# Building the one-hot rows of a PEER gate map for four tokens per VectorE instruction

## The chip, the cores and the metric

One core of one Trainium2 chip runs one program. The metric is the device time of one execution in microseconds (us). The span in the profile is the time from the first to the last instruction of the execution that the profiler recorded.

## What is computed

The reference is one decoder layer for 512 prompt tokens and 8 sample tokens (520 tokens, width 2048): norms, differential attention, a state-space branch, cross attention, and at the end a PEER feed-forward part. Only the last part is touched. For each token and each of 8 heads it takes the best 16 of 128x128 product keys, and sums the chosen experts with gates:

```
sv, si = lax.top_k(s, P_TOPK)
cand = sv[..., 0, :, None] + sv[..., 1, None, :]
cid = si[..., 0, :, None] * P_NKEYS + si[..., 1, None, :]
fs, fi = lax.top_k(cand.reshape(...), P_TOPK)
eid = jnp.take_along_axis(cid.reshape(...), fi, axis=-1)
g = jax.nn.softmax(fs, axis=-1)
act = jax.nn.gelu(jnp.einsum('td,thkd->thk', tb, u_tab[eid]), approximate=False)
return jnp.einsum('thk,thkd->td', g * act, v_tab[eid])
```

Each token so has 128 chosen experts (8 heads x 16), each with a high index (0 to 127), a low index (0 to 127) and a gate.

## The kernel before

The kernel splits the tokens of the PEER part in two. For the first 256 tokens it **gathers**: per token, GpSimd (the POOL queue) issues an indirect DMA of 128 rows of `peer_u` (L1777), and VectorE takes their products with the token (L1746, `row_dve`); later the same with `peer_v` (L1754). There are 512 such gathers, `ROWS`, over four buffers (`row(s)`), and gather s waits until VectorE has used gather s-4. For the other 264 tokens (`TD`) it goes **through all experts**: the whole `up` table streams through TensorE (L1792, `up_pe`), the result goes through Gelu (L1803) and is multiplied with a map of gates (L1812), and then the whole `down` table streams through TensorE (L1827).

The map of gates for these 264 tokens is made in a stage of its own, the **gate stage**. For a token, `gates_dve` makes two 128x128 tiles from the row `iota` (0 to 127 along the free axis): `low`, one where the iota equals the low index of the expert in this partition, and `high`, the gate where the iota equals the high index. TensorE multiplies the two (`gates_pe`, L1880), which gives the 128x128 map of that token. The work goes in groups of four tokens, NQ = 66 groups:

- VectorE: L1871 (`low`) and L1872 (`high`) for each of the four tokens, eight instructions; the last one raises `s_hot`.
- TensorE: waits for `s_hot`, four products (eight weight loads and eight matmuls in the profile, since fp32 goes in two passes), raises `s_gm` (shown as `s_osum`, whose semaphore it shares).
- ScalarE: copies the four maps out (L1894) and every fourth group issues a store to DRAM (L1897).

The tiles `hots` are in two buffers. `hold(dve, s_gm, q - 1)` at the start of group q makes VectorE wait until TensorE has finished group q-2.

The order on VectorE is written by hand in `experts_dve`: three groups, then two gather rows (`U_IN_GATES`), then three groups again, 22 times. I call these five pieces a triple. On TensorE twelve `up` tiles come before the stage, the other experts' work behind it. Behind the last group ScalarE stores the last part of the map, SyncE loads it back (L1919, L1921), and only then, in its queue, come the next `up` tiles (L1907).

`Order` is a helper: `o.step(ins)` lets the instruction raise a semaphore and makes VectorE wait for it, `o.last(ins)` lets it raise the semaphore without a wait.

Of the kernel before, what the change touches and what calls it, by code (L numbers as in the profile page):

```python
# [16 lines left out]
ALU = mybir.AluOpType  # L17
# [3 lines left out]
P = 128  # L21
# [38 lines left out]
def stream_places():  # L60

    places, tile, loads, uses = {}, 0, [0] * RING, [0, 0]
    for name, runs, slots, pairs in STREAM:
# [7 lines left out]
        else:  # L71
            for p in pairs:
# [12 lines left out]
              iota=P)  # L85
# [14 lines left out]
def hold(eng, sem, value):  # L100

    if isinstance(value, int) and value <= 0:
        return
    eng.wait_ge(sem, value)
# [44 lines left out]
def decoder_step(nc, a):  # L149
    ctx = ExitStack()  # L150
    with ctx:
# [3 lines left out]
        def sem(name):  # L155
            return ctx.enter_context(nc.semaphore(name))
# [22 lines left out]
        def carve(at, *shape, of=None):  # L179
            n = int(np.prod(shape))  # L180
            v = (arena if of is None else of)[:, at:at + n]
            if len(shape) == 2:
                v = v.rearrange("p (a b) -> p a b", b=shape[1])
            elif len(shape) == 3:
                v = v.rearrange("p (a b c) -> p a b c", b=shape[1], c=shape[2])
            return v, at + n
# [4 lines left out]
        def co(name, rows=P):  # L191
            return con[0:rows, CONST_AT[name][0]:CONST_AT[name][1]]
# [1279 lines left out]
        hots, _ = carve(at, 4, 4 * P)  # L1472
# [22 lines left out]
        flat, at = carve(at, 3, TD)  # L1495
# [56 lines left out]
        s_qz, s_pk, s_hot, s_s8, s_picked3, s_xd = (sem(n) for n in ("s_qz", "s_pk", "s_hot", "s_s8", "s_picked3", "s_xd"))  # L1552
# [88 lines left out]
        def block_keys(dve, o, b, hd, src):  # L1641

            k = slice(hd * TOPK, (hd + 1) * TOPK)
            best_keys(dve, o, P, src, fsum[:, b, k], fa[:, b, k], fb[:, b, k],
                      sid[:, b, hd * 2 * TOPK:(hd + 1) * 2 * TOPK])
# [42 lines left out]
        def pick_dve(dve, o, k, b, dst):  # L1688

            per = lambda v: v.rearrange("p (h k) -> p h k", k=TOPK)  # L1690
            fs, g = per(fsum[:, b, :]), per(gw[:, b, :])
            dve.tensor_tensor(g, fs, fs[:, :, 0:1].broadcast_to([P, PH, TOPK]), ALU.subtract).then_inc(s_oh, 1)
            one4 = one.rearrange("p (h k) n -> p h k n", k=TOPK)
            for c, f in enumerate((fa, fb)):
                o.step(dve.tensor_tensor(one, f[:, b, :][:, :, None].broadcast_to([P, P, TOPK]),
                                         co("iota")[:, None, 0:TOPK].broadcast_to([P, P, TOPK]), ALU.is_equal))
                si = sid[:, b, :].rearrange("p (h n) -> p h n", n=2 * TOPK)[:, :, c * TOPK:(c + 1) * TOPK]
                o.step(dve.tensor_tensor(one4, one4, si[:, :, None, :].broadcast_to([P, PH, TOPK, TOPK]), ALU.mult))
                o.step(dve.tensor_reduce(dst[:, c, :], one, AX_X, ALU.add))
            if b < 2:  # L1700
                dve.scalar_tensor_tensor(out=eid[:, b, :], in0=dst[:, 0, :], scalar=float(PK), in1=dst[:, 1, :],
                                         op0=ALU.mult, op1=ALU.add).then_inc(s_eid, 1)
            dve.wait_ge(s_ge, k + 1)
            o.step(dve.tensor_reduce(gtmp[:, 0, :], g, AX_X, ALU.add))
            o.step(dve.reciprocal(gtmp[:, 1, :], gtmp[:, 0, :]))
            o.step(dve.tensor_tensor(g, g, gtmp[:, 1, :][:, :, None].broadcast_to([P, PH, TOPK]), ALU.mult))
            if b >= 2:
                dve.sem_inc(s_pk, 1)  # L1708
# [5 lines left out]
        def pick8_dve(dve, o, k):  # L1714
            r = slice(0, 8 * TS)
            g = sel8[r, 2, :]
            dve.tensor_scalar(g, fsum8[r], fsum8[r, 0:1], None, ALU.subtract).then_inc(s_oh, 1)
            for c, f in enumerate((fa8, fb8)):
                o.step(dve.tensor_tensor(one8, f[r][:, :, None].broadcast_to([8 * TS, TOPK, TOPK]),
                                         co("iota")[r, None, 0:TOPK].broadcast_to([8 * TS, TOPK, TOPK]), ALU.is_equal))  # L1720
                o.step(dve.tensor_tensor(one8, one8, sid8[r, c * TOPK:(c + 1) * TOPK][:, None, :]
                                         .broadcast_to([8 * TS, TOPK, TOPK]), ALU.mult))
                o.step(dve.tensor_reduce(sel8[r, c, :], one8, AX_X, ALU.add))
            dve.wait_ge(s_ge, k + 1)
            o.step(dve.tensor_reduce(gtmp[r, 0, 0:1], g, AX_X, ALU.add))
            o.step(dve.reciprocal(gtmp[r, 1, 0:1], gtmp[r, 0, 0:1]))
            o.step(dve.tensor_scalar(g, g, gtmp[r, 1, 0:1], None, ALU.mult))
            dve.sem_inc(s_s8, 1)
# [28 lines left out]
        def rows_dve(dve, o, s0, s1):  # L1757
            for s in range(s0, s1):
                row_dve(dve, o, s)
# [45 lines left out]
        def gate_dve(dve, o, j):  # L1805

            r, k = j // EG, j % EG
            dve.wait_ge(s_gl, j + 1)
            if k == 0:
                dve.wait_ge(s_gt[r % 2], 32 * (r // 2 + 1))  # L1810
            w = wt[:, j % (2 * EG), 0:2 * P].rearrange("p (b t) -> p b t", t=16)
            dve.tensor_tensor(w, w, gate[r % 2].rearrange("p (b n) -> p b n", n=P)[:, :, k * 16:(k + 1) * 16],  # L1812
                              ALU.mult).then_inc(s_w, 1)
            if k == EG - 1:
                s = r % 2 * EG
                w = wt[:, s:s + EG, 2 * P:TD]
                dve.tensor_tensor(w, w, gts[:, r % 2, :].rearrange("p (j t) -> p j t", t=TS), ALU.mult).then_inc(s_w, 1)
# [42 lines left out]
            act.activation(flat[:, :, 2 * P:TD], ptr[:, 3 * P:3 * P + 3 * TS].rearrange("p (i n) -> p i n", n=TS),  # L1860
                           ACT.Copy).then_inc(s_trc, 1)

        def gates_dve(dve, q):

            if q == 0:
                dve.wait_ge(s_trc, 3)
            hold(dve, s_gm, q - 1)
            low, high = hots[:, q % 2 * 2, :], hots[:, q % 2 * 2 + 1, :]
            for i in range(4):
                t = 4 * q + i  # L1870
                dve.tensor_scalar(low[:, i * P:(i + 1) * P], co("iota"), flat[:, 1, t:t + 1], None, ALU.is_equal)  # L1871
                m = dve.tensor_scalar(high[:, i * P:(i + 1) * P], co("iota"), flat[:, 0, t:t + 1], flat[:, 2, t:t + 1],  # L1872
                                      ALU.is_equal, ALU.mult)
            m.then_inc(s_hot, 1)

        def gates_pe(pe, q):
            pe.wait_ge(s_hot, q + 1)
# [124 lines left out]
        def experts_dve(dve, o):  # L2002
            pick_dve(dve, o, 0, 0, sel[:, 0:2, :])
            done = 0
            for hd in range(PH):
                o.settle()
                o.enter()
                block_keys(dve, o, 3, hd, lambda c: later3[:, hd, c * PK:(c + 1) * PK])
                rows_dve(dve, o, done, done + U_IN_PICKS)
                done += U_IN_PICKS  # L2010
            dve.sem_inc(s_picked3, 1)
            o.settle()
            o.enter()
            r = slice(0, 8 * TS)
            best_keys(dve, o, 8 * TS, lambda c: near8[r, c, :], fsum8[r], fa8[r], fb8[r], sid8[r])
            dve.wait_ge(s_used, done)
            pick_dve(dve, o, 1, 2, sel[:, 2:4, :])
            pick_dve(dve, o, 2, 3, sel[:, 4:6, :])
            pick8_dve(dve, o, 3)
            for q in range(NQ):  # L2020
                gates_dve(dve, q)
                if q % 3 == 2:
                    rows_dve(dve, o, done, done + U_IN_GATES)
                    done += U_IN_GATES
            for j in range(2 * EG):
                gate_dve(dve, o, j)
            for st in range(STEPS):
                if st % EG == 0:
                    o.settle()
                    o.enter()  # L2030
                middle = (done + rows_by(st)) // 2
                rows_dve(dve, o, done, middle)
                if st:
                    down_dve(dve, 2 * st - 2)
                    down_dve(dve, 2 * st - 1)
                if EG <= st < STEPS - EG:
                    gate_dve(dve, o, st + EG)
                if EG <= st < 2 * EG:
                    if st == EG:
                        dve.wait_ge(s_gm, NQ)  # L2040
                    block_keys(dve, o, 1, st - EG, lambda c: later1[:, st - EG, c * PK:(c + 1) * PK])
                if st == 2 * EG:
                    dve.wait_ge(s_used, middle)
                    pick_dve(dve, o, 4, 1, sel[:, 0:2, :])
                rows_dve(dve, o, middle, rows_by(st))
                done = rows_by(st)
            down_dve(dve, 2 * STEPS - 2)
            down_dve(dve, 2 * STEPS - 1)
# [315 lines left out]
```

## Time and profile before

| What | Value |
|---|---|
| Runs of the kernel before | 4054.94, 4057.95, 4066.22 us, median 4057.95 us |
| The profiled execution: own time | 4054.11 us |
| The profiled execution: span | 4052.6 us |
| TensorE busy / VectorE busy / POOL busy | 87% / 60% / 27% of the span |
| The gate stage (first L1871 to last L1872) | 2031.67 to 2258.9 us |
| Chain that ended last: TensorE / VectorE / DMA | 71% / 17% / 5% |
| Mean granted clock of TensorE | 0.922 of full speed |

An instruction's "us" is the time from its start to its end in the record. Two neighbours on one engine can overlap in these records, so the sum of durations and the time that a row of instructions takes are two different numbers; the start of one to the start of the next is called the pitch below.

### The profile page before, as it was taken

To read this page: it belongs to the slowest core of one execution; us is meant where nothing else is said; L and a number is where in the kernel's file an instruction comes from. 1 tells how busy PE (TensorE), PEld (TensorE's weight loads), DVE (VectorE), ACT (ScalarE), POOL (GpSimd) and SP (SyncE) were. 2 spreads that over 40 slices of the span, in tenths; PEclk is the share of its full clock that TensorE was granted. 3 is DMA by queue.
4 is the path that set the end of the run, shared out by engine and by line. 5 is a ranking of instruction groups with operands and counts; after the bars stand their busy time and mean duration, and the time that the engine had idled before them with its cause. 6 is when DMAs were issued, how large, how long until landed. Compare 5 with 4: busy or idle time off the path is not lost.

```text
span 4052.6 us, 41054 instructions
## 1 busy us (share of the span) xinstructions
PE 3513.3 (87%) x15709; PEld 2890.9 (71%) x15709; DVE 2421.4 (60%) x3966; ACT 451.0 (11%) x782; POOL 1084.6 (27%) x641
## 2 busy tenths in 40 slices
PE   8999899998999979860045799999999999999997
PEld 6777576665888767750044688888888888888885
DVE  4444425656224346879999579655555555555557
ACT  2222212222001210200023100000000000000000
POOL 0000001111000000056433233444444444444443
PEclk9999898998999879985566899999999999999998
DMA  3121213444322311398567799999999999999999
GB/s 130 63 73 57 69 52 115 152 141 157 122 78 102 119 55 47 135 395 330 218 228 280 260 387 359 404 388 388 390 401 399 390 381 388 391 388 387 383 370 370
DMA packets 197935, 1007.23 MB, mean 249 GB/s; under 512 B 21058, under 2 KB 54098, under 8 KB 101522
## 3 DMA queue, kind: packets, MB, share of 16 engines
q0 software_dynamic: 89616, 593.91, 37.8%
q1 hardware_dynamic: 105458, 393.85, 25.6%
q10 hardware_dynamic: 2704, 17.32, 1.0%
q8 instruction: 105, 1.72, 0.2%
q14 instruction: 52, 0.43, 0.0%
HBM read 971.14 MB, written 33.85 MB: 248 GB/s over the span
## 4 chain that ended last, share of the span: by engine, by line
PE 71%; DVE 17%; DMA 5%; POOL 3%; issue 3%; ACT 1%; SPq 0%; ACTq 0%; DVEq 0%; another core or an unknown queue 0%; POOLq 0%
PE pj L310 23%; PE pj L1827 19%; PE pst L1792 18%; DVE arena L1746 3%; POOL x L1777 3%; DMA x<-in_peer_u,arena 2%; DMA x<-in_peer_v,arena 2%; PE pj L1444 1%; PE pst L934 1%; DVE h L1754 1%; DVE arena L1872 1%; DVE arena L1002 1%; DVE arena L1003 1%; DVE arena L1871 1%; PE pj L307 1%
## 5 line engine op out<-in xcount | busy, mean ns | idle before, releaser
L1792 PE MATMUL pst<-mix,ring 128*128 128x264 f32 x4096 | 939.3, 388 | 22.8 <-DMA ring<-in_up 22.8
L1827 PE MATMUL pj<-arena,ring 128*128 128x264 f32 x4096 | 937.0, 388 | 13.7 <-DVE h L1839 12.6
L1792 PEld LDWEIGHTS pst<-mix,ring 128*128 128x128 f32 x4096 | 783.0, 191 | 160.4 <-DMA ring<-in_up 26.1
L1827 PEld LDWEIGHTS pj<-arena,ring 128*128 128x128 f32 x4096 | 782.0, 191 | 150.3 <-issue 15.2
L310 PE MATMUL pj<-h,ring 128*128 128x260 f32 x3584 | 835.5, 391 | 20.3 <-DVE h L277 11.6
L310 PEld LDWEIGHTS pj<-h,ring 128*128 128x128 f32 x3584 | 683.4, 193 | 164.4 <-issue 49.9
L1777 POOL DMA_INDIRECT x<-in_peer_u,arena x256 | 514.7, 2010 | 775.0 <-DVE arena L1746 562.3
L1777 POOL DMA_INDIRECT x<-in_peer_v,arena x256 | 491.8, 1921 | 694.7 <-DVE h L1754 587.5
L1754 DVE SCALAR_TENSOR_TENSOR h<-x,arena,h 128x2048 f32<-128x2048 f32 x256 | 601.4, 2349 | 52.5 <-DMA x<-in_peer_v,arena 36.6
L1746 DVE CUSTOM_DVE_ANT_0 arena<-x,mix 128x2048 f32<-128x2048 f32 x256 | 586.2, 2290 | 56.9 <-DMA x<-in_peer_u,arena 36.4
L1803 ACT ACTIVATE arena<-pst 128x264 f32<-128x264 f32 x128 | 49.9, 390 | 1708.9 <-PE pst L1792 1708.9
L310 PE MATMUL pj<-mix,ring 128*128 128x260 f32 x1024 | 224.8, 383 | 1.4 <-DVE mix L1157 1.4
L310 PEld LDWEIGHTS pj<-mix,ring 128*128 128x128 f32 x1024 | 194.5, 190 | 31.4 <-issue 1.8
L1812 DVE TENSOR_TENSOR arena<-arena,h 128x256 f32<-128x256 f32 x64 | 26.7, 424 | 301.5 <-ACT arena L1803 300.1
L1812 DVE TENSOR_TENSOR arena<-arena,mix 128x256 f32<-128x256 f32 x64 | 26.5, 423 | 290.4 <-ACT arena L1803 278.2
L1846 PE MATMUL ptr<-con,arena 128*128 128x128 f32 x3 | 0.9, 440 | 208.4 <-DVEq L1708 208.4
L1846 PEld LDWEIGHTS ptr<-con,arena 128*128 128x128 f32 x3 | 0.5, 212 | 208.8 <-DVEq L1708 208.8
L283 DVE TENSOR_TENSOR x<-pj,x 128x520 f32<-128x520 f32 (+1 forms) x32 | 22.4, 699 | 183.1 <-PE pj L310 159.5
L594 POOL DMA_DIRECT2D out_k_out<-arena x8 | 4.5, 565 | 455.9 <-DVE arena L566 455.9
L1880 PE MATMUL pov<-arena 128*128 128x128 f32 x264 | 61.4, 406 | 57.2 <-DVE arena L1872 57.2
L1839 DVE TENSOR_TENSOR h<-pj,h 128x264 f32<-128x264 f32 x256 | 98.7, 424 | 20.5 <-PE pj L1827 20.5
L1880 PE MATMUL ptr<-arena 128*128 128x128 f32 x264 | 61.0, 404 | 53.7 <-DVE arena L1872 53.7
(387 smaller groups left out, 2713.4 us busy)
## 6 DMA issues: line engine op xcount, KB each, us to landing
ring<-in_up SPq DMA_DIRECT2D x128, 1024.0 KB, 8.2
ring<-in_down SPq DMA_DIRECT2D x256, 512.0 KB, 7.9
ring<-in_w SPq DMA_DIRECT2D x84, 1024.0 KB, 4.8
x<-in_cache_k POOLq DMA_DIRECT2D x32, 512.0 KB, 5.1
x<-in_cache_v POOLq DMA_DIRECT2D x32, 512.0 KB, 3.7
gates<-mix ACTq DMA_DIRECT2D x8, 1024.0 KB, 4.0
gates<-h ACTq DMA_DIRECT2D x8, 1024.0 KB, 4.8
mix<-gates SPq DMA_DIRECT2D x8, 1024.0 KB, 13.5
```

What stands on the lines that cost most here:

```text
L307: m = pe.matmul(pj[:, pb, 0, 0:NM], w, src[:, c, :], start=(c == 0), stop=(c == DC - 1))
L310: m = pe.matmul(pj[:, pb, b, 0:half], w, src[:, c, b * half:(b + 1) * half], start=(c == 0), stop=(c == DC - 1))
L934: m = pe.matmul(pst[0:AH, b, :], a5[:, k, :], kv[:, k, b * 512:(b + 1) * 512], start=(k == 0), stop=(k == PAGES - 1))
L1746: dve.tensor_tensor_reduce(out=junk, in0=row(s), in1=hnat, scale=1.0, scalar=0.0, op0=ALU.mult, op1=ALU.add, accum_out=adot[:, n:n + 1]).t ...
L1754: dve.scalar_tensor_tensor(out=acc, in0=row(s), scalar=wexp[:, n:n + 1], in1=acc, op0=ALU.mult, op1=ALU.add).then_inc(s_used, 1)
L1777: pool.indirect_dma_start(out=row(s), out_offset=None, in_=a["peer_u"] if s % (2 * P) < P else a["peer_v"], in_offset=bass.IndirectOffsetO ...
L1792: m = pe.matmul(pst[:, j % 2, 0:TD], ring[:, j % 2, c * P:(c + 1) * P], hd_[:, c, :], start=(c == 0), stop=(c == DC - 1))
L1803: act.activation(wt[:, j % (2 * EG), :], pst[:, j % 2, 0:TD], ACT.Gelu).then_inc(s_gl, 1)
L1812: dve.tensor_tensor(w, w, gate[r % 2].rearrange("p (b n) -> p b n", n=P)[:, :, k * 16:(k + 1) * 16], ALU.mult).then_inc(s_w, 1)
L1827: m = pe.matmul(sums(n), value_tile(n)[:, k * P:(k + 1) * P], wt[:, r % 2 * EG + k, :], start=(k == 0), stop=(k == EG - 1))
L1839: dve.tensor_tensor(xd_[:, c, :], sums(n), xd_[:, c, :], ALU.add).then_inc(s_ev, 1)
L1880: m = pe.matmul((ptr, pov)[q % 2][:, i * P:(i + 1) * P], hots[:, q % 2 * 2, i * P:(i + 1) * P], hots[:, q % 2 * 2 + 1, i * P:(i + 1) * P], ...
```

## The change

The eight instructions of a group become three. `iota` is read as 128 x 4 x 128 with a stride of 0 over the four tokens, the index of a token as 128 x 4 x 128 with a stride of 0 over the 128 columns. Two compares write `high` and `low` for all four tokens (128x512 each), and a third instruction multiplies `high` by the gates in place. It has to wait for the first compare, so this one is a `step`; the multiply is a `step` too, and the semaphore `s_hot` is raised by an instruction of its own behind that wait, since the multiply's own signal goes to the ordering semaphore (`s_dve`).

```
-        def gates_dve(dve, q):
+        def gates_dve(dve, o, q):
 
             if q == 0:
                 dve.wait_ge(s_trc, 3)
             hold(dve, s_gm, q - 1)
-            low, high = hots[:, q % 2 * 2, :], hots[:, q % 2 * 2 + 1, :]
-            for i in range(4):
-                t = 4 * q + i
-                dve.tensor_scalar(low[:, i * P:(i + 1) * P], co("iota"), flat[:, 1, t:t + 1], None, ALU.is_equal)
-                m = dve.tensor_scalar(high[:, i * P:(i + 1) * P], co("iota"), flat[:, 0, t:t + 1], flat[:, 2, t:t + 1],
-                                      ALU.is_equal, ALU.mult)
-            m.then_inc(s_hot, 1)
+            per = lambda v: v.rearrange("p (t n) -> p t n", n=P)
+            low, high = per(hots[:, q % 2 * 2, :]), per(hots[:, q % 2 * 2 + 1, :])
+            iota = co("iota")[:, None, :].broadcast_to([P, 4, P])
+            value = lambda i: flat[:, i, 4 * q:4 * q + 4][:, :, None].broadcast_to([P, 4, P])
+            o.step(dve.tensor_tensor(high, iota, value(0), ALU.is_equal))
+            o.last(dve.tensor_tensor(low, iota, value(1), ALU.is_equal))
+            o.step(dve.tensor_tensor(high, high, value(2), ALU.mult))
+            dve.sem_inc(s_hot, 1)
```

VectorE's order before, from the end of a triple's third group over its two gather rows to the next group (the name in brackets is what an instruction waits for; a gather row is a product L1746 and the read of its sum):

```order
L1871 TENSOR_SCALAR arena<-con,arena 128x128
L1872 TENSOR_SCALAR arena<-con,arena 128x128
L1746 ISA arena<-x,mix 128x2048 [waits s_qn,s_got0]
L1746 ISA arena 128x1
L1746 ISA arena<-x,mix 128x2048 [waits s_qn,s_got1]
L1746 ISA arena 128x1
L1871 TENSOR_SCALAR arena<-con,arena 128x128 [waits s_osum]
L1872 TENSOR_SCALAR arena<-con,arena 128x128
```

The pair L1871 and L1872 stands four times in each group. Inside a group, and from it to the next group, nothing waits for an instruction of VectorE itself. The same place after the change (the compares are L1872 for `high` and L1873 for `low`, the product is L1874):

```order
L1872 TENSOR_TENSOR arena<-con,arena 128x512 [waits s_dve,s_osum]
L1873 TENSOR_TENSOR arena<-con,arena 128x512 [waits s_dve]
L1874 TENSOR_TENSOR arena<-arena 128x512
L1746 ISA arena<-x,mix 128x2048 [waits s_dve,s_qn,s_got0]
L1746 ISA arena 128x1
L1746 ISA arena<-x,mix 128x2048 [waits s_qn,s_got1]
L1746 ISA arena 128x1
L1872 TENSOR_TENSOR arena<-con,arena 128x512 [waits s_osum]
```

L1873 now waits for L1872; L1874 goes unheld behind L1873; and what follows L1874, the next group's L1872 or the gather row, waits for L1874. Between that wait and what follows stands the semaphore instruction, which the order doesn't list. Nothing moves on another engine or queue.

## Rows read from the trace of the kernel before

**Rows 1.** Windows: us, busy us (x instructions) of each engine, PEclk, DMA share, GB/s
```profile
2031.00:2260.00 229.00, 118.16 (x532) 107.06 (x533) 217.38 (x613) 69.33 (x66) 81.72 (x42) 0.66 0.69 261
```

**Rows 2.** Groups of instructions, window 2031 to 2262: busy us, mean ns | idle before
```profile
L1746 DVE CUSTOM_DVE_ANT_0 arena<-x,mix 128x2048 f32<-128x2048 f32 x44 | 100.7, 2288 | 3.2
L1872 DVE TENSOR_SCALAR arena<-con,arena 128x128 f32<-128x128 f32 x264 | 89.4, 339 | 0.0
...
L1871 DVE TENSOR_SCALAR arena<-con,arena 128x128 f32<-128x128 f32 x264 | 78.5, 298 | 16.3 <-ACT arena L1860 8.4 <-PE ptr L1880 4.0 <-PE pov L1880 3.9
```

**Rows 3.** Timeline of VectorE over one triple: start us, us, engine, line, operation
```profile
2105.41 0.28 DVE L1871 TENSOR_SCALAR arena<-con,arena 128x128 f32<-128x128 f32 x1
2105.61 0.34 DVE L1872 TENSOR_SCALAR arena<-con,arena 128x128 f32<-128x128 f32 x1
2105.87 0.48 DVE L1871 TENSOR_SCALAR arena<-con,arena 128x128 f32<-128x128 f32 x1
...
2107.24 0.35 DVE L1871 TENSOR_SCALAR arena<-con,arena 128x128 f32<-128x128 f32 x1
...
2109.49 0.29 DVE L1871 TENSOR_SCALAR arena<-con,arena 128x128 f32<-128x128 f32 x1 [0.36 <-PE pov L1880]
...
2111.30 2.28 DVE L1746 CUSTOM_DVE_ANT_0 arena<-x,mix 128x2048 f32<-128x2048 f32 x1
...
2115.96 0.28 DVE L1871 TENSOR_SCALAR arena<-con,arena 128x128 f32<-128x128 f32 x1
```

**Rows 4.** Timeline of all engines, the same triple: TensorE and POOL
```profile
2103.57 2.73 POOL L1777 DMA_INDIRECT x<-in_peer_u,arena  x1 [6.57 <-DVE arena L1746]
...
2106.61 0.93 POOL L1777 DMA_INDIRECT x<-in_peer_u,arena  x1 [0.30 <-issue]
...
2107.37 2.08 PE L1880 MATMUL pov<-arena 128*128 128x128 f32 x8 [4.98 <-DVE arena L1872]
...
2111.44 1.35 PE L1880 MATMUL pov<-arena 128*128 128x128 f32 x8 [0.18 <-DVE arena L1872]
```

**Rows 5.** Chain that ended last, window 2255 to 2290: start us, us, what
```profile
2258.98 1.17 PE pov L1880 x8
...
2261.31 5.33 DMA gates<-mix
...
2275.49 6.88 DMA ring<-in_up
```

**Rows 6.** Timeline of VectorE, 128x512 with a broadcast operand and no wait behind it
```profile
793.51 0.69 DVE L1036 TENSOR_TENSOR arena<-arena 128x512 f32<-128x512 f32 x1
794.12 1.22 DVE L1044 TENSOR_TENSOR arena<-arena 128x1024 f32<-128x1024 f32 x1
```

**Rows 7.** Groups of VectorE by shape: busy us, mean ns | idle before
```profile
L1695 DVE TENSOR_TENSOR arena<-arena,con 128x2048 f32<-128x2048 f32 x8 | 18.3, 2290 | 0.1
```

**Rows 8.** Timeline of VectorE: step with semaphore instruction, then a plain step
```profile
1157.03 0.70 DVE L283 TENSOR_TENSOR x<-pj,x 128x520 f32 x1 [11.74 <-PE pj L310]
1157.88 0.70 DVE L287 TENSOR_TENSOR arena<-x 128x520 f32 x1 [0.15 <-DVE x L283]
1158.61 0.70 DVE L288 TENSOR_TENSOR arena<-arena 128x520 f32<-128x520 f32 x1
```

**Rows 9.** Timeline of all engines: a step, its semaphore instruction (L1708), TensorE behind it
```profile
2019.41 0.29 DVE L1706 TENSOR_TENSOR arena<-arena 128x128 f32<-128x128 f32 x1
2019.81 0.50 PEld L1846 LDWEIGHTS pov<-con,arena 128*128 128x128 f32 x3 [14.64 <-DVEq L1708]
```

**Rows 10.** Timeline of VectorE: two queue instructions between two operations
```profile
1680.85 0.17 DVE L1639 TENSOR_SCALAR arena<-arena 128x32 f32<-128x32 uint32 x1
1681.23 0.88 DVE L1653 COPY arena<-pst 128x256 f32<-128x256 f32 x2 [0.21 <-DVE arena L1639]
```

**Rows 11.** Two lines by instruction: min/median/max ns, first and last start
```profile
L1812 DVE TENSOR_TENSOR arena<-arena,mix x64: 411/424/427, 2275.8 to 3839.3; 128x256 f32<-128x256 f32 x64
...
L1698 DVE TENSOR_TENSOR arena<-arena x8: 2291/2291/2294, 1697.9 to 2493.4; 128x2048 f32<-128x2048 f32 x8
```

More of the change, by code:

```diff
@@ L2020, in experts_dve @@
             for q in range(NQ):
-                gates_dve(dve, q)
+                gates_dve(dve, o, q)
                 if q % 3 == 2:
```

## The prediction, made before the changed kernel was run

> **What bounds the kernel now.** I looked first for the stage that the change touches and asked whether anything runs beside it that sets the time instead. The windows show that in the gate stage VectorE is busy for 217 of 229 us, while TensorE is busy 118 us at a mean granted clock of 0.66, and ScalarE 69 us [rows 1]. The groups of that window say who waits for whom: VectorE's idle time is 16.3 us before L1871, 8.4 of it once at the start, and 7.9 us for TensorE's L1880; before the 44 gather rows it is idle for only 3.2 us, so their DMAs are there in time [rows 2]. The stage is a VectorE row of work with one short wait in it.
>
> Behind the stage the chain goes without a gap: the last products, the store of the last maps, the loads on SyncE, and only behind these, in the same queue, the next `up` tile, for which TensorE waits until 2282 us [rows 5]. Both the tiles and the gathers go through fixed buffers in a fixed order, so nothing later can start earlier when the stage ends later. I count each microsecond of the stage as one of the kernel.
>
> **What a triple costs now.** The timeline of one triple gives it in pitches [rows 3]. L1871 to L1872 is 0.20 us and L1872 to the next L1871 is 0.26, less than their durations of 0.28 and 0.34: neighbours overlap. A group without a wait takes 2107.24 - 2105.41 = 1.83 us. The third group of a triple begins at 2109.49, 4.08 us after the first: it needs the buffer that TensorE frees, whose run began at 2107.37 and took 2.08 us [rows 3, 4]. All three groups take 2111.30 - 2105.41 = 5.89 us, the two gather rows 2115.96 - 2111.30 = 4.66 us, together 10.55 us. Check: 22 triples less one pair of rows are 22 x 10.55 - 4.66 = 227.4 us, and the stage from its first L1871 to the last gather row's start is 227.2 us.
>
> **What a group costs after the change.** Three 128x512 instructions with two SBUF operands.
> - A broadcast operand costs nothing by the rows. The nearest, L1036, is a 128x512 product whose second operand is broadcast along its last axis, as `value(i)` is; it takes 0.69 us, and the next one, which does not wait, starts 0.61 us after it [rows 6]. L1695 compares `iota` with an index, both broadcast, and takes 2.29 us for 2048 elements, (2.29 - 0.69)/1536 = 1.04 ns an element, one element in about a nanosecond, and L287, which has no broadcast operand, takes 0.70 us for 520 [rows 7, 8].
> - The first compare is a step. Plain steps cost their duration and 0.03 more: L287 to L288 is 0.73 us at 0.70 duration [rows 8]. So 0.69 + 0.03 to 0.04 = **0.73 us**.
> - The second compare has no wait behind it: **0.61 us** [rows 6].
> - The product is a step with a semaphore instruction behind it. From L283 to L287, which has just these two, is 0.85 us at 0.70 duration, 0.15 idle [rows 8]. So 0.69 + 0.15 = **0.84 us**. Where the queue has one more instruction to go through, the gap is 0.21 [rows 10]; this holds for the gather row behind a third group, which waits for `s_qn` and `s_got` besides. I add **0.06 us** once per triple.
>
> A group is 0.73 + 0.61 + 0.84 = **2.18 us** against 1.83 before. The saved instructions were cheap ones: eight of them had a mean pitch of 0.23 us, three of these have 0.73.
>
> **Does the wait for TensorE stay?** A step with a semaphore instruction starts TensorE 0.11 us after the end of the operation (L1706 ends at 2019.70, L1846 starts at 2019.81) [rows 9]. TensorE's first run in a triple so starts 0.73 + 0.61 + 0.69 + 0.11 = 2.14 us after the group, in place of 1.96, and ends 2.08 later, at 4.22 us; with 0.04 to hand over, the buffer is free at 4.26. The third group asks for it at 2 x 2.18 = 4.36 us. So the 0.36 us of waiting disappears, just. It is the one credit in the sum. ScalarE, 1.06 us per map copy and off the chain, sees groups further apart and costs nothing. POOL's fetches are released by the gather rows, which come 0.7 us later and find their data earlier.
>
> **The sum.** Three groups: 3 x 2.18 + 0.06 = 6.60 us; before 5.89. That is 0.71 us per triple, times 22 = **15.6 us** longer. The profiled execution took 4054.1 us, so 4069.7; the median of the runs shown is 3.8 us above the profiled execution, which gives **4073.6 us**, and I say 4074. Bounds of a group: at the low end the queue part behind the product is hidden and costs only the step's 0.04 (rival A); at the high end each product shows the 0.21 of rows 10, 2.24 us a group and 3 x 2.24 + 0.06 = 6.78, or 19.6 us in all.
>
> The Trainium skill, page "VectorE: DVE Perf Modes", section "The DRAIN you can't avoid", says that the next operation does not start until the pipe is empty and that a semaphore costs nothing extra, and draws from it that one should minimize the number of operations. The same page, in "Two Vector instructions with no wait between them", has an instruction that is not held start earlier. The trace is with the second: a pitch of 0.20 us at a duration of 0.28. By the first rule the change would gain, which is rival B.
>
> **Rivals.**
> A, the handoff is hidden. If the semaphore instruction runs under the product's tail, the product costs 0.73 us and a group 2.07. TensorE's run starts at about 2.08 and ends at 4.16, the third group starts at 4.20 instead of 4.14, and the three take 4.20 + 2.07 = 6.27 us: 0.38 x 22 = 8.4 us, 4066 us. For it: fused waits elsewhere cost 0.04. Against it: 0.15 in every row of the same shape.
>
> B, it ends on the other side: VectorE's durations add. Then a group before costs 4 x (0.298 + 0.339) = 2.55 us [rows 2], and after 3 x 0.69 + 0.11 = 2.18, a gain of 0.37 x 66 = 24 us, 4034 us. It decides for a gain as soon as three groups take less than 5.89 us, 1.96 each. Against it: the durations of rows 2 sum to 168 + 101 us, with the idle time 288, more than the 229 us of the stage, and the pitches of rows 3.
>
> C, the stage isn't bounding behind it: something between 2260 us and the end has slack, and the time stays at 4058 us. Against it: rows 5.
>
> D, POOL blocks the new instructions. POOL's first job of a pair runs from 2103.57 for 2.73 us, 0.9 us into the first group, the second for 0.93 us [rows 4]. If a two-operand instruction had to wait for both, this is 1.83 x 22 = 40 us more: 4114 us. Against it: hundreds of two-operand instructions run beside POOL's jobs later, and the 64 of L1812 never exceed 427 ns at a median of 424, nor the 8 of L1698 2294 ns at 2291 [rows 11]. The Trainium skill, page "SBUF — State Buffer", section "Who interferes with whom", says that a VectorE instruction with two SBUF inputs contends with a GpSimd instruction that reads SBUF; the old instructions have one such input and a scalar. The trace shows nothing of it on VectorE.
>
> **How the numbers follow.** A change under 0.3%, 12.2 us, can hardly be told from none here. The forecast (13 to 20 us) gets 0.70, A 0.20, B 0.03, C 0.03, D 0.04. Slower by over 0.3%: the forecast but for 0.02 at its low edge, D, and 0.01 of A with other drift, 0.73. Within 0.3%: the rest of A, C and that edge, 0.24. Faster: 0.03. The range goes from A's 4066 less 4 us of scatter between runs (the three shown lie from 3 below to 8 above their median) to the forecast's high end, 4058 + 19.6 = 4078, with 6 us of scatter: 4062 to 4084. B and D stay outside.
>
> **What would show it.** In the changed profile: L1872, L1873, L1874 with 66 instructions each at 0.69 us, so VectorE's busy time in these lines falls from 168 to 137 us while the stage grows from 227 to about 243 us; pitches 0.73, 0.61, 0.84; no idle time before L1872 put down to L1880; the triple 11.26 us; the gather rows at 4.66 us a pair; and from the end of the stage to the end of the kernel the same number of microseconds as before. A group under 1.96 us, or a shorter stretch behind the stage, would prove me wrong.

## The result and the profile after

| | Before | After |
|---|---|---|
| Median (6 runs each) | 4058.33 us (4054.94 to 4066.22) | 4076.7 us (4075.01 to 4083.41) |
| Ratio, 95% interval | | 1.0046 (1.0033 to 1.0059) |
| Profiled execution: own time | 4054.11 us | 4075.01 us |
| Gate stage: first VectorE compare to start of TensorE's last run | 2031.67 to 2258.98, 227.3 us | 2036.34 to 2280.03, 243.7 us |
| From that start to the end of the span | 1793.6 us | 1793.5 us |
| Start of the stage | 2031.7 us | 2036.3 us |

The kernel became 18.4 us slower by the medians. Of the 21 us between the two profiled executions, 16.4 are in the stage, 4.7 lie ahead of it, and none behind it. The 4.7 us ahead of the stage, where the two kernels have the same instructions, I take for scatter: over the nine profiles of this case the stage starts anywhere from 2031.4 to 2039.7 us, with the same instructions ahead of it.

The page of the changed kernel has VectorE at the same 60% of the span, with 330 instructions fewer:

```profile
PE 3522.8 (86%) x15709; PEld 2892.6 (71%) x15709; DVE 2431.9 (60%) x3636; ACT 450.9 (11%) x782; POOL 1077.4 (26%) x641
```

The windows of the stage, then the groups of instructions in it, which answer to [rows 1, 2]:

```profile
2036.30:2280.00 243.70, 127.90 (x520) 110.17 (x520) 225.87 (x282) 68.11 (x66) 83.48 (x42) 0.60 0.66 244
```

```profile
L1746 DVE CUSTOM_DVE_ANT_0 arena<-x,mix 128x2048 f32<-128x2048 f32 x42 | 96.3, 2293 | 8.7 <-DVE arena L1874 5.5 <-DVE arena L1746 1.2
...
L1873 DVE TENSOR_TENSOR arena<-con,arena 128x512 f32<-128x512 f32 x66 | 45.7, 692 | 2.3
L1872 DVE TENSOR_TENSOR arena<-con,arena 128x512 f32<-128x512 f32 x66 | 45.6, 691 | 15.2 <-ACT arena L1860 8.4 <-PE ptr L1881 0.7
L1874 DVE TENSOR_TENSOR arena<-arena 128x512 f32<-128x512 f32 x66 | 45.2, 684 | 0.0
```

The three lines of the gates are busy 45.7 + 45.6 + 45.2 = 136.5 us, against 89.4 + 78.5 = 167.9 before [rows 2]. Someone who reads busy time alone would book 31 us saved; the stage is 16 us longer. The 7.9 us of waiting for TensorE are down to 0.7, and even these were not TensorE's: they are two entries, 0.15 us at a pitch of 0.84, and 0.5 us at the one pitch of 1.18 us in the stage (L1874 at 2152.64 to L1872 at 2153.82), which the changed kernel with three buffers has just so. The timeline of VectorE over one triple shows the rest, and answers to [rows 3]:

```profile
2104.03 0.69 DVE L1872 TENSOR_TENSOR arena<-con,arena 128x512 f32<-128x512 f32 x1
2104.75 0.69 DVE L1873 TENSOR_TENSOR arena<-con,arena 128x512 f32<-128x512 f32 x1
...
2105.36 0.69 DVE L1874 TENSOR_TENSOR arena<-arena 128x512 f32<-128x512 f32 x1
...
2106.15 1.78 PEld L1881 LDWEIGHTS ptr<-arena 128*128 128x128 f32 x8 [5.98 <-DVEq L1875]
...
2106.19 0.69 DVE L1872 TENSOR_TENSOR arena<-con,arena 128x512 f32<-128x512 f32 x1
...
2108.36 0.69 DVE L1872 TENSOR_TENSOR arena<-con,arena 128x512 f32<-128x512 f32 x1
...
2110.64 2.29 DVE L1746 CUSTOM_DVE_ANT_0 arena<-x,mix 128x2048 f32<-128x2048 f32 x1 [0.26 <-DVE arena L1874]
...
2115.31 0.69 DVE L1872 TENSOR_TENSOR arena<-con,arena 128x512 f32<-128x512 f32 x1
```

The pitches are 0.72, 0.61 and 0.83 us, the three groups take 6.61 us and the triple 11.28 us. The chain at the end of the stage has the handoff in it in every group: 0.03 us from the product's end to the semaphore instruction L1875, 0.02 for that instruction and 0.09 from it to the start of the next compare.

```profile
2277.15 0.61 DVE arena L1874
2277.76 0.03 issue
2277.78 0.02 DVEq L1875
2277.81 0.09 issue
2277.89 0.70 DVE arena L1872
2278.60 0.02 issue
2278.62 0.69 DVE arena L1873
```

Behind the stage the chain is the one of before [rows 5], 21 to 22 us later: store, loads, and the `up` tile.

```profile
2280.03 1.17 PE pov L1881 x8
...
2282.36 4.52 DMA gates<-mix
...
2297.47 6.36 DMA ring<-in_up
```

### The profile page after: what moved, and what is told of

Read it like the earlier page. It is cut to its first block, busy times and chain, and to the rows that moved or that the text cites. A ratio compares the mean times of both kernels' runs of the same rounds, so it can differ in the third digit from the quotient of the medians.

```text
span 4073.5 us, 40790 instructions
## 1 busy us (share of the span) xinstructions
PE 3522.8 (86%) x15709; PEld 2892.6 (71%) x15709; DVE 2431.9 (60%) x3636; ACT 450.9 (11%) x782; POOL 1077.4 (26%) x641
## 4 chain that ended last, share of the span: by engine, by line
PE 73%; DVE 15%; DMA 5%; POOL 2%; issue 2%; ACT 1%; SPq 0%; DVEq 0%; ACTq 0%; another core or an unknown queue 0%; POOLq 0%
PE pj L310 22%; PE pj L1827 20%; PE pst L1792 20%; DVE arena L1746 3%; POOL x L1777 2%; DMA x<-in_peer_u,arena 2%; PE pj L1444 1%; DMA x<-in_peer_v,arena 1%; PE pst L934 1%; DVE arena L1873 1%; DVE arena L1872 1%; DVE arena L1874 1%; DVE arena L1002 1%; DVE arena L1003 1%; PE pj L307 1%
## 5 line engine op out<-in xcount | busy, mean ns | idle before, releaser
L1746 DVE CUSTOM_DVE_ANT_0 arena<-x,mix 128x2048 f32<-128x2048 f32 x256 | 586.6, 2291 | 65.4 <-DMA x<-in_peer_u,arena 39.3
```

The lines of the kernel that those rows point to most:

```text
L1746: dve.tensor_tensor_reduce(out=junk, in0=row(s), in1=hnat, scale=1.0, scalar=0.0, op0=ALU.mult, op1=ALU.add, accum_out=adot[:, n:n + 1]).t ...
```

## The experiments

The theory: the stage is VectorE's row of pitches, with one wait for TensorE; a hold (a wait for an instruction of VectorE itself that hasn't ended yet) costs what the next instruction can't overlap. The rivals: the size and kind of the work itself (128x512 fp32 with two operands in SBUF), the durations, and TensorE as the real pace. All seven kernels ran beside the kernel before, whose median was 4058.3 us, and 4057.7 beside the late wait and the mixed ones. In the table "three groups" is from the first compare of a triple to its first gather row, read from the timeline of each, in a triple that starts near 2100 us; the median over the 22 triples is within 0.01 us of it in every kernel.

| Kernel | Three groups, expected | Measured | Median us | Ratio to before (95%) |
|---|---|---|---|---|
| before | | 5.89 | 4058 | |
| changed | 6.60 | 6.61 | 4076.7 | 1.0046 (1.0033 to 1.0059) |
| changed, no handoff | 6.15 | 6.12 | 4062.4 | 1.0015 (1.0005 to 1.0024) |
| changed, late wait | 6.26 | 6.30 | 4067.3 | 1.0023 (1.0014 to 1.0033) |
| changed, both | 5.9 | 5.89 | 4058.7 | 1.0002 (0.9992 to 1.0011) |
| changed, three buffers | 6.60 | 6.62 | 4076.1 | 1.0048 (1.0031 to 1.0064) |
| before, three buffers | 5.5 | 5.42 | 4049.4 | 0.9974 (0.9964 to 0.9985) |
| mixed, two buffers | 5.53 | 5.52 | 4050.8 | 0.9982 (0.9972 to 0.9992) |
| mixed, three buffers | 4.92 | 4.89 | 4038.9 | 0.9949 (0.9932 to 0.9965) |

### The handoff alone

```
-            o.step(dve.tensor_tensor(high, high, value(2), ALU.mult))
-            dve.sem_inc(s_hot, 1)
+            dve.tensor_tensor(high, high, value(2), ALU.mult).then_inc(s_hot, 1)
```

> The changed kernel, but the product raises s_hot itself and nothing waits for it. Theory (the extra time is made of holds and starts between instructions on VectorE): a group has pitches 0.73, 0.61 and 0.61 us, 1.95 in all. TensorE then starts at 2.08 and frees the buffer at 4.20, later than 2 x 1.95, so the wait of the third group comes back, with 0.3 us. Three groups take 4.20 + 1.95 = 6.15 us against 6.61 in the changed kernel and 5.89 before: about 10 us less than the changed kernel, 5.7 us more than before (ratio to before 1.0014). Rival (the semaphore instruction runs under the product's tail and the cost is somewhere else): the pitch behind the product stays, no gain on the changed kernel, ratio 1.0045.

The time fell to 4062.4 us, 14 us less than the changed kernel's, where 10 were expected. The timeline of VectorE, the start of a triple, then its second and third group, then the gather row:

```profile
2099.51 0.69 DVE L1872 TENSOR_TENSOR arena<-con,arena 128x512 f32<-128x512 f32 x1
...
2101.45 0.68 DVE L1872 TENSOR_TENSOR arena<-con,arena 128x512 f32<-128x512 f32 x1
2102.17 0.69 DVE L1873 TENSOR_TENSOR arena<-con,arena 128x512 f32<-128x512 f32 x1
2102.78 0.69 DVE L1874 TENSOR_TENSOR arena<-arena 128x512 f32<-128x512 f32 x1
2103.70 0.69 DVE L1872 TENSOR_TENSOR arena<-con,arena 128x512 f32<-128x512 f32 x1 [0.23 <-PE ptr L1880]
...
2105.63 2.28 DVE L1746 CUSTOM_DVE_ANT_0 arena<-x,mix 128x2048 f32<-128x2048 f32 x1
```

The pitch behind the product is 0.60 where nobody waits, and the wait for TensorE is back, 0.23 us of idle time. By the triples the gain is (6.61 - 6.12) x 22 = 10.8 us; the medians have 3 more, within the scatter of the changed kernel's interval (0.0013 of the ratio is 5 us). The rival, a hidden handoff, is out. This edit takes away the wait and the semaphore instruction together. No run takes away only one of the two; a wait with no such instruction costs 0.11 us at the first compare (0.72 against 0.61), which leaves as much for the instruction, by that comparison.

### The first wait alone, and both

```
-            o.step(dve.tensor_tensor(high, iota, value(0), ALU.is_equal))
+            o.last(dve.tensor_tensor(high, iota, value(0), ALU.is_equal))
+            made = o.n
             o.last(dve.tensor_tensor(low, iota, value(1), ALU.is_equal))
+            dve.wait_ge(s_dve, made)
```

> The changed kernel with only the first wait moved behind the second compare; the product stays a step with a semaphore instruction behind it. Theory: pitches 0.61, 0.61 and 0.84 us, 2.06 a group; TensorE starts at 2.02 and frees the buffer at 4.14, about when the third group asks for it. Three groups take 4.14 + 2.06 + 0.06 = 6.26 us against 6.61 in the changed kernel: 8 us less than it, ratio to before 1.0025. Together with the run without the handoff this prices the two parts apart. Rival (the wait costs nothing once there is a second instruction in flight anyway): ratio 1.0045 as in the changed kernel.

The wait is still there, but it no longer shows: the product starts at 2101.91, 1.20 us after the first compare, which took 0.69. Measured 6.30 us for three groups and 4067.3 us; the pitch of the first compare is 0.60 to 0.61 in place of 0.72:

```profile
2100.71 0.69 DVE L1872 TENSOR_TENSOR arena<-con,arena 128x512 f32<-128x512 f32 x1
2101.31 0.69 DVE L1874 TENSOR_TENSOR arena<-con,arena 128x512 f32<-128x512 f32 x1
2101.91 0.71 DVE L1876 TENSOR_TENSOR arena<-arena 128x512 f32<-128x512 f32 x1
2102.77 0.69 DVE L1872 TENSOR_TENSOR arena<-con,arena 128x512 f32<-128x512 f32 x1
...
2107.01 2.29 DVE L1746 CUSTOM_DVE_ANT_0 arena<-x,mix 128x2048 f32<-128x2048 f32 x1 [0.26 <-DVE arena L1876]
```

With both edits:

> As the first run, and the wait for the first compare moved behind the second compare, so that it is over when it is reached. Theory: three pitches of 0.61 us, 1.83 us a group, which by chance is the group of before; the wait for TensorE is back at 0.36 us. Three groups take 5.9 us as before, ratio to before 1.000. Rival (work in a 128x512 fp32 instruction with two SBUF operands is what costs, holds or not): it stays above before by more than half of the 18 us, ratio 1.002 or more.

```profile
2103.01 0.69 DVE L1872 TENSOR_TENSOR arena<-con,arena 128x512 f32<-128x512 f32 x1
2103.61 0.69 DVE L1874 TENSOR_TENSOR arena<-con,arena 128x512 f32<-128x512 f32 x1
2104.21 0.71 DVE L1876 TENSOR_TENSOR arena<-arena 128x512 f32<-128x512 f32 x1
...
2107.09 0.69 DVE L1872 TENSOR_TENSOR arena<-con,arena 128x512 f32<-128x512 f32 x1 [0.36 <-PE ptr L1882]
...
2108.90 2.29 DVE L1746 CUSTOM_DVE_ANT_0 arena<-x,mix 128x2048 f32<-128x2048 f32 x1
```

Three instructions at a pitch of about 0.61 give 1.83 us, the group of before, the wait for TensorE is back at its 0.36, and the kernel is at the time of before, ratio 1.0002. So all that the changed kernel lost it lost to the two holds: 0.11 us at the first compare and 0.22 behind the product in each of 66 groups, and 0.12 more before the gather rows, less the wait for TensorE, about 0.4 us per triple. This also says why nothing was won without them: the work of three large instructions in this kernel costs as much as that of eight small ones.

### Three buffers, in both kernels

The buffers of a further pair lie where data of the steps before the stage was. In the changed kernel:

```
-        hots, _ = carve(at, 4, 4 * P)
+        hots, _ = carve(at, 6, 4 * P)
...
-            hold(dve, s_gm, q - 1)
+            hold(dve, s_gm, q - 2)
...
-            low, high = per(hots[:, q % 2 * 2, :]), per(hots[:, q % 2 * 2 + 1, :])
+            low, high = per(hots[:, q % 3 * 2, :]), per(hots[:, q % 3 * 2 + 1, :])
```

TensorE's operands in `gates_pe` go by `q % 3` in the same way.

> The changed kernel with three pairs of one-hot buffers in place of two, so that group q waits for TensorE's group q-3. Theory: TensorE no longer holds VectorE up in the changed kernel, so nothing is gained: same time as the changed kernel, ratio to before 1.0045. Rival (TensorE at its low clock sets the pace of the longer stage): VectorE gets ahead of it and the stage shortens, by 2 us or more.

```profile
2101.61 0.69 DVE L1872 TENSOR_TENSOR arena<-con,arena 128x512 f32<-128x512 f32 x1
...
2108.23 2.29 DVE L1746 CUSTOM_DVE_ANT_0 arena<-x,mix 128x2048 f32<-128x2048 f32 x1 [0.26 <-DVE arena L1874]
```

No gain: 4076.1 us, 6.62 us. TensorE does not set the pace of the changed stage. The same edit in the kernel before:

> The kernel before with three pairs of one-hot buffers. Theory: the wait of 0.36 us in each of 22 triples was real time, and it is the credit that the changed kernel took: 5.89 falls to 5.5 us, 8 us in all, 4050 us, ratio 0.998. Rival (what is gained there is waited for at the gather rows or at ScalarE's copies): no gain.

The groups of its stage have no idle time for TensorE left; the 8.4 us are the start of the stage:

```profile
L1871 DVE TENSOR_SCALAR arena<-con,arena 128x128 f32<-128x128 f32 x264 | 79.4, 302 | 8.4 <-ACT arena L1860 8.4
```

```profile
2102.05 0.28 DVE L1871 TENSOR_SCALAR arena<-con,arena 128x128 f32<-128x128 f32 x1
...
2107.47 2.30 DVE L1746 CUSTOM_DVE_ANT_0 arena<-x,mix 128x2048 f32<-128x2048 f32 x1
```

It gained 8.9 us by the medians, 0.47 us per triple by the timeline (10.3 us). I had expected 0.36, the idle time; a start after a wait costs some more than the idle time that the profile books. In the kernel before, the pitch across the wait is 0.70 us (2108.79 to 2109.49) where it is 0.26 without one, 0.44 more; the rest is that three unwaited groups took 5.42 and not 3 x 1.83 = 5.49. So the wait was real time, and the credit that I gave the changed kernel was real too. The gain is one of the medians, though. In the profiled execution, at 4053.62 us the slowest of the nine of this kernel, the stage is 9.0 us shorter and the stretch behind it 8.8 us longer than before: near 2540 us TensorE waits 12.1 us for an `up` tile (`ring<-in_up`), where it waited 5.0 before. Why was not tried; the other eight executions took 4043.1 to 4052.0 us.

### Mixed: one large compare, four small ones

`low` needs one compare and nothing else, so it can be made by one instruction that nobody waits for; `high` keeps the small instructions, which do compare and product in one:

```
+            per = lambda v: v.rearrange("p (t n) -> p t n", n=P)
+            dve.tensor_tensor(per(low), co("iota")[:, None, :].broadcast_to([P, 4, P]),
+                              flat[:, 1, 4 * q:4 * q + 4][:, :, None].broadcast_to([P, 4, P]), ALU.is_equal)
             for i in range(4):
                 t = 4 * q + i
-                dve.tensor_scalar(low[:, i * P:(i + 1) * P], co("iota"), flat[:, 1, t:t + 1], None, ALU.is_equal)
                 m = dve.tensor_scalar(high[:, i * P:(i + 1) * P], co("iota"), flat[:, 0, t:t + 1], flat[:, 2, t:t + 1],
                                       ALU.is_equal, ALU.mult)
```

> The kernel before with low made by one 128x512 compare without any wait, and high by the four instructions with two scalars as before. Theory: 0.61 in place of 4 x 0.20 us, so 1.64 us a group, but TensorE frees the first buffer only at 1.77 + 2.08 + 0.04 = 3.89 us. Three groups take 3.89 + 1.64 = 5.53 us in place of 5.89: 8 us less than before, ratio 0.998. Rival (durations count, not pitches: one instruction of 0.69 against four of 0.30): 0.51 us a group, 34 us less, ratio 0.992.

> As the run before, with three pairs of buffers. Theory: the wait for TensorE goes and three groups take 3 x 1.64 = 4.92 us, 0.97 less than before in each of 22 triples: 21 us less than before, 4037 us, ratio 0.9948, the fastest of all. Rival (the gather rows' data or ScalarE's copies now come late, or the time saved is waited for at the tables behind the stage): less than 14 us saved, ratio 0.9965 or above.

With two buffers a third of the 0.19 us saved per group turns into a longer wait for TensorE before the third group of a triple, 0.54 us in place of 0.36:

```profile
2106.21 0.68 DVE L1870 TENSOR_TENSOR arena<-con,arena 128x512 f32<-128x512 f32 x1
2106.81 1.11 DVE L1874 TENSOR_SCALAR arena<-con,arena 128x128 f32<-128x128 f32 x4
...
2110.09 0.69 DVE L1870 TENSOR_TENSOR arena<-con,arena 128x512 f32<-128x512 f32 x1 [0.54 <-PE pov L1882]
...
2111.73 2.29 DVE L1746 CUSTOM_DVE_ANT_0 arena<-x,mix 128x2048 f32<-128x2048 f32 x1
```

With three buffers the wait is gone and the group takes 1.63 us, 4038.9 us for the kernel, 19 us faster than before and 38 faster than the change (in the profiled execution the stage is 21.6 us shorter than before, and the stretch behind it 2.4 us longer):

```profile
2103.31 0.69 DVE L1870 TENSOR_TENSOR arena<-con,arena 128x512 f32<-128x512 f32 x1
2103.91 1.11 DVE L1874 TENSOR_SCALAR arena<-con,arena 128x128 f32<-128x128 f32 x4
...
2104.94 0.69 DVE L1870 TENSOR_TENSOR arena<-con,arena 128x512 f32<-128x512 f32 x1
...
2108.20 2.28 DVE L1746 CUSTOM_DVE_ANT_0 arena<-x,mix 128x2048 f32<-128x2048 f32 x1
```

The durations' rival asked for 0.992 with two buffers and is out: 0.9982.

## Why the prediction was right

- **The stage sets the end.** Right. 16.4 us more in the stage, the stretch behind it the same to 0.1 us. The seven further kernels moved the median by what they moved in the stage, to within 3 us. In single executions this holds less well: against 1793.6 us before, the stretch behind the stage took 1793.4 to 1796.0 us in six of them and 1802.4 in the kernel before with three buffers. Rival C is out.
- **A group.** 2.18 us predicted (0.73, 0.61, 0.84), 2.16 to 2.17 measured (0.72, 0.61, 0.83). The three prices came from other lines of the same trace that have the same pattern of holds [rows 6, 8]; the 0.06 for the gather row was sized at half of what it was, 0.12 (a pitch of 0.95 from L1874 to the gather row, 0.83 elsewhere), 1.3 us in all, which the group's 0.01 to 0.02 too much made up for.
- **TensorE starts 2.14 us after the group.** Right on VectorE's side: 2106.15 - 2104.03 = 2.12. The wait of 0.36 us vanished, as foreseen by a margin of 0.1 us (4.36 against 4.26); three buffers then changed nothing.
- **The sum.** 15.6 us expected, 243.7 - 227.3 = 16.4 measured in the stage; by the triples it is 22 x (11.28 - 10.55) = 16.1, and the rest is the single pitch of 1.18 us, 0.35 more than the others; what caused it is open, but only the three kernels with the semaphore instruction in them show it, once each. The medians say 18.4 with an interval of 13 to 24 us, which holds both. 4074 was predicted, 4076.7 measured. That the total came so close is in part luck: the scatter between executions stood in the range and not in the sum, and the six of the kernel before lie 11 us apart, the six of the changed one 8 us.
- **Rival A**, a hidden handoff (8.4 us), is refuted by the pitch of 0.83 and by the run without the handoff. **Rival B**, durations that add, is refuted by the slower result itself. The Trainium skill's page "VectorE: DVE Perf Modes", section "Two Vector instructions with no wait between them", says of held instructions alone that they start only when every earlier one has finished. The trace agrees for the instructions with no wait: a 128x512 one follows after 0.61 of 0.69 us. The page's held instructions are held for where their operands start, which no run here tries; here it was a wait on a semaphore, and behind it the next one followed after 0.72. The rule of the page's section "The DRAIN you can't avoid", that a semaphore costs nothing extra (there on eight `tensor_copy`), is borne out for raising one, since the second compare raises `s_dve` and the product follows it after 0.61, and not for waiting on it: the same three instructions take 2.17 us with their waits and 1.83 without.
- **Rival D**, POOL blocking the two-operand instructions, is refuted: the longest of the changed kernel's compares took 694 ns, and the longest product 686 (line by instruction, min/median/max, here the second compares), although POOL's first fetch of a pair ran beside the first compare (2101.93 to 2104.91 us in the triple shown) and its second beside the other two (timeline):

```profile
L1873 DVE TENSOR_TENSOR arena<-con,arena x66: 691/691/694, 2037.1 to 2278.6; 128x512 f32<-128x512 f32 x66
```

```profile
2105.22 1.03 POOL L1777 DMA_INDIRECT x<-in_peer_u,arena  x1 [0.30 <-issue]
```

That job took 1.03 us where it took 0.93 beside the small instructions [rows 4]. The kind of the instructions alone doesn't explain it: with both edits, and with the late wait, the same three instructions ran beside it and it took 0.93 to 0.94 us in nearly every triple. Nobody waited for it.

## What to carry to other kernels

Price a rewrite of small VectorE instructions by pitches, start to start, and not by durations or by their count: eight instructions at 0.20 to 0.26 us were as cheap as three of 0.61. Then count the holds that the rewrite brings: a product split off its compare needs one, and a semaphore raised by an instruction of its own another; here these two were the whole loss (0.11 us and 0.22 us per group), and moving the wait one instruction later and letting the last instruction raise the semaphore gave it all back. Before shortening the producer, look at who frees its buffer: with two buffers the mixed version had 0.37 us per triple, with three 1.00.

## What the runs showed of the hardware that I had not expected

In the triple shown, TensorE's third run took 1.35 us in the kernel before [rows 4], but 2.08 us in the changed one, as slow as the first two:

```profile
2106.16 2.07 PE L1881 MATMUL ptr<-arena 128*128 128x128 f32 x8 [5.79 <-DVEq L1875]
...
2108.32 2.08 PE L1881 MATMUL pov<-arena 128*128 128x128 f32 x8
...
2110.49 2.08 PE L1881 MATMUL ptr<-arena 128*128 128x128 f32 x8
```

One triple is not the stage: in both kernels the third run takes anything from 1.16 to 2.08 us from triple to triple, with a median of 1.49 us before and 2.03 after. The mean over all 66 runs went from 1.86 to 1.96 us, and the mean granted clock of the stage from 0.66 to 0.60 of full speed, between its two levels of 1.2 and 2.4 GHz. So TensorE got slower clocks although no instruction of its own had changed.

What goes with the lower clock in the nine kernels is how the first two runs of a triple follow each other. In the changed kernel, with two or three buffers, there are 0.09 us between them, and the clock of the stage is 0.60 and 0.61. In the other seven the second run follows the first without a gap, and the clock is 0.65 to 0.67; the gap before the third run, 0.19 us before and none in the kernel before with three buffers (0.67), makes no such difference. That the gap is the cause was not tried by itself. The lower clock had no price here, since VectorE no longer waited for a buffer.
